# The branch and output products of the first mixer as three fp32r passes with split weights

## What was changed

The products of brA, brB, brC and out become three fp32r passes. The weights are handled in 24 units of eight tiles a layer (two blocks of brA or brB, one of brC or out). ScalarE copies a unit's high part to a buffer of two units; VectorE writes the difference over the weights in the ring slot itself. Both happen two units ahead, at steps put into the common list; the first two units are split among the state-space steps. The inputs are split once each: the attention outputs after the fourth "cb" step, the state-space output in four pairs, the merged rows one by one. The high pass of a block waits for the high part of its unit and the third pass for the low part. The squares of x for the next norm are taken by ScalarE block by block during the out products, no longer in a loop behind them, and several scratch buffers share space to make room.

```diff
...
+AHEAD = 2
+def split_units(steps):
+    units = []
+    for s in steps:
+        if s[0] == "branch":
+            if s[1] in ("brA", "brB") and s[2] % 2:
+                units[-1].append(s[1:])
+            else:
+                units.append([s[1:]])
+    return units
...
+def with_splits(steps, units):
+    early = {0: ("y", "", 3), 1: ("y", "", 4)}
+    after = {early[u]: [] for u in early}
+    for u in range(len(units)):
+        at = early[u] if u < AHEAD else ("proj" if units[u - AHEAD][-1][0] == "gate" else "branch", *units[u - AHEAD][-1])
+        after[at] = after.get(at, []) + [("wsplit", "", u)]
+    for at, step in [(("cb", "", 3), ("ysplit", "", 0)), (("y", "", 2), ("xsplit", "", 0)), (("y", "", 4), ("xsplit", "", 1)),
+                     (("y", "", 6), ("xsplit", "", 2)), (("branch", "brB", 3), ("xsplit", "", 3))] \
+            + [(("branch", "brC", min(k + 1, KD - 1)), ("msplit", "", k)) for k in range(KD)]:
+        after[at] = after.get(at, []) + [step]
+    return [s for step in steps for s in [step] + after.get(step, [])]
...
+SPACE = 131 * 256
+XC_AT, Y_AT, MERGED_AT, HIGH_AT = 9 * T, 49 * T, 73 * T + 8, 98 * T + 96
+LOW1 = [("xc_low", XC_AT, 8 * T), ("y_low", Y_AT, 8 * T), ("merged_low", MERGED_AT, 8 * T),
+        ("w_high", HIGH_AT, AHEAD * UNIT), ("y_high", HIGH_AT + 8 * T, 8 * T), ("xc_high", HIGH_AT + 16 * T, 8 * T),
+        ("merged_high", HIGH_AT + 24 * T, 8 * T)]
...
-        ring = sb("ring", [P, RING, SLOT])
+        with nc.sbuf_tensor("ring", [P, RING, SLOT], F32) as ring:
+            pass
+        ring_low = sb("ring_low", [P, RING, SLOT], F32R)
...
+            def weights_free(eng, n):
+                if n >= AHEAD:
+                    eng.wait_ge(S("tiles_used"), USED1[units[n - AHEAD][-1]][0])
+            def weights_low(dve, n):
+                for i, (g, c0, cols, at) in enumerate(pieces(unit_tiles[n], base)):
+                    dve.wait_ge(high_sem(n), high_count(n) + i + 1)
+                    dve.tensor_tensor(ring_low[:, g % RING, c0:c0 + cols], ring[:, g % RING, c0:c0 + cols],
+                                      w_high[:, n % AHEAD, at:at + cols], ALU.subtract).then_inc(S("w_low"), 1)
+            def split_product(pe, b, ps, high, low):
+                n, (t0, t1) = unit_of[b], TILES1[b]
+                first = b in (("out", 0), ("gate", 8))
+                pe.wait_ge(high_sem(n), high_count(n) + made(n))
+                if b == ("brA", 0):
+                    pe.wait_ge(S("y_low"), 2)
+                if b == ("brC", 0):
+                    pe.wait_ge(S("xc_low"), 4)
+                wide = range(t1 - t0)
+                order = [(p_, k) for p_ in range(3) for k in wide] if b != ("out", 0) else \
+                    [(p_, k) for k in wide for p_ in range(3)]
+                waited = False
+                for i, (p_, k) in enumerate(order):
+                    if p_ == 2 and not waited:
+                        pe.wait_ge(S("w_low"), low_count(n) + made(n))
+                        waited = True
+                    if first and p_ < 2:
+                        name = ("m_" if b[0] == "out" else "h_") + ("low" if p_ else "high")
+                        pe.wait_ge(S(name), k + 1)
+                    c0 = (t0 + k - unit_tiles[n][0]) * P
+                    g, r0 = (base + (t0 + k) // TPS) % RING, (t0 + k) % TPS * P
+                    w_ = ring_low[:, g, r0:r0 + P] if p_ == 2 else w_high[:, n % AHEAD, c0:c0 + P]
+                    m = pe.matmul(ps, w_, (low if p_ == 1 else high)[:, k, :], start=i == 0, stop=i == len(order) - 1)
+                m.then_inc(S("tiles_used"), USED1[b][1])
...
+                        if (kind, j) in unit_of:
+                            high, low = {"brA": lambda: (y_high[:, 0:4, :], y_low[:, 0:4, :]),
+                                         "brB": lambda: (y_high[:, 4:8, :], y_low[:, 4:8, :]),
+                                         "brC": lambda: (xc_high, xc_low),
+                                         "out": lambda: (merged_high, merged_low)}[kind]()
+                            split_product(pe, (kind, j), ps[:, 0:T], high, low)
+                            if kind == "out" and j >= 2:
+                                next_sum(pe, "b", j - 2)
+                            continue
...
-                            if kind == "out" and j == 0:
-                                pe.wait_ge(S("merged"), 8 + k + 1)
...
+            def square_of_x(act, j):
+                act.wait_ge(S("br_free"), br_index["out", j] + 1)
+                act.activation(h[:, j, :], x[:, j, :], ACT.Square).then_inc(S("b_next_squares"), 1)
...
+                    elif step == "wsplit" and not by_pool(j):
+                        weights_free(act, j)
+                        for g, c0, cols, at in pieces(unit_tiles[j], base):
+                            act.wait_ge(full[g % RING], 16 * (g // RING + 1))
+                            act.activation(w_high[:, j % AHEAD, at:at + cols], ring[:, g % RING, c0:c0 + cols],
+                                           ACT.Copy).then_inc(high_sem(j), 1)
+                    elif step == "ysplit":
+                        for n, src in enumerate((ya, yb)):
+                            act.activation(flat(y_high[:, 4 * n:4 * n + 4, :]), flat(src),
+                                           ACT.Copy).then_inc(S("y_high"), 1)
+                    elif step == "xsplit":
+                        norm_ready(act, ("ssm", j))
+                        act.activation(flat(xc_high[:, 2 * j:2 * j + 2, :]), flat(xc[:, 2 * j:2 * j + 2, :]),
+                                       ACT.Copy).then_inc(S("xc_high"), 1)
+                    elif step == "msplit":
+                        act.wait_ge(S("merged"), KD + j + 1)
+                        act.activation(merged_high[:, j, :], merged[:, j, :], ACT.Copy).then_inc(S("m_high"), 1)
...
-                        if j == 0:
-                            act.preload_act_table_set("natural_log_exp_and_others")
+                        act.preload_act_table_set("natural_log_exp_and_others")
+                    elif step == "branch" and kind == "out" and j:
+                        square_of_x(act, j - 1)
...
+                    elif step == "wsplit":
+                        weights_low(dve, j)
+                    elif step == "ysplit":
+                        for n, src in enumerate((ya, yb)):
+                            dve.wait_ge(S("y_high"), n + 1)
+                            dve.tensor_tensor(flat(y_low[:, 4 * n:4 * n + 4, :]), flat(src),
+                                              flat(y_high[:, 4 * n:4 * n + 4, :]), ALU.subtract).then_inc(S("y_low"), 1)
+                    elif step == "xsplit":
+                        dve.wait_ge(S("xc_high"), j + 1)
+                        pair = slice(2 * j, 2 * j + 2)
+                        dve.tensor_tensor(flat(xc_low[:, pair, :]), flat(xc[:, pair, :]), flat(xc_high[:, pair, :]),
+                                          ALU.subtract).then_inc(S("xc_low"), 1)
+                    elif step == "msplit":
+                        dve.wait_ge(S("m_high"), j + 1)
+                        dve.tensor_tensor(merged_low[:, j, :], merged[:, j, :], merged_high[:, j, :],
+                                          ALU.subtract).then_inc(S("m_low"), 1)
...
-            xt, bmt, xw = cut(2048, (2, 1024)), cut(512), cut(1024)
+            xt = cut(2048, (2, 1024))
+            assert used["at"] == MERGED_AT, used["at"]
+            merged = cut(8 * T, (8, T))
+            bmt, xw = flat(merged[:, 0:2, :]), flat(merged[:, 2:6, :])
             prev, cbm = cut(1024, (4, T)), cut(1024, (4, T))
             seg, ec, cme = cut(1024, (2, 2, T)), cut(512, (2, 2, P)), cut(512, (2, 2, P))
-            merged, tmp = cut(2048, (8, T)), cut(512, (2, T))
-            dt, dtt, cs, wend, na, dcol = cut(T), cut(T), cut(T), cut(T), cut(1), cut(80)
+            cs, na, dcol = cut(T), cut(1), cut(80)
+            dt, dtt = [flat(cme[:, n, :, :]) for n in range(2)]
+            wend, tmp = flat(ec[:, 0, :, :]), seg[:, 0, :, :]
+            assert used["at"] <= HIGH_AT, used["at"]
...
-                    steps_act(act, Engine(act, "act"), STEPS1B)
-                    act.preload_act_table_set("natural_log_exp_and_others")
-                    next_squares(act, "b", lambda j: (S("br_free"), br_index["out", j] + 1))
+                    steps_act(act, Engine(act, "act"), plan.b)
+                    square_of_x(act, KD - 1)
+                    act.wait_ge(S("b_next_squares"), KD)
...
```

More of the change, by code:

```diff
@@ L235, in __init__ @@
         self.a = steps1a(layer)
-        order = self.a + STEPS1B
+        self.units = split_units(STEPS1B)
+        self.b = with_splits(STEPS1B, self.units)
+        order = self.a + self.b
         self.mix = [(kind, j, j if step == "pad" else WIDTH.get(kind, 8)) for step, kind, j in order
@@ L312, in build, with open_work @@
         work = {}
-        def open_work():
+        def open_work(low_views=()):
```

(73 more changed lines are left out.)

## What the kernel has to compute

```python
for l in range(DEPTH):
    ...
    proj = h @ w_in[l]
    ...                    # two attentions (ya, yb: 512 wide), one state-space mixer (ys: 1024 wide)
    ga, gb, gc = jnp.split(jax.nn.sigmoid(gates), 3, axis=-1)
    merged = ga * (ya @ w_branch_a[l]) + gb * (yb @ w_branch_b[l]) + gc * (ys @ w_branch_c[l])
    x = x + g_m * (merged @ w_out[l])

    h = _rmsnorm(x, norm_ffn[l]) * (1 + sc_f) + sh_f
    u = _causal_dwconv(h @ ffn_w_up[l], ffn_conv_w[l], ffn_conv_b[l])
    ua, uv = jnp.split(u, 2, axis=-1)
    x = x + g_f * ((jax.nn.silu(ua) * uv) @ ffn_w_down[l])
```

## Where the time went without the edit

| | |
|---|---|
| time, median of 3 runs | 2521.34 us (2517.33 to 2521.93) |
| profiled execution: its time, its span | 2522.0 us, 2520.1 us |
| TensorE matmul busy | 2358.9 us, 94% |
| VectorE busy | 1469.4 us, 58% |
| ScalarE busy | 1031.2 us, 41% |
| GpSimd busy | 52.6 us, 2% |
| mean granted TensorE clock | 0.963 |

### Profiler output for the unedited kernel

The page is one execution under the profiler, slowest core; times in us unless marked ns, Lnnn a source line. Parts: engine busy times, 40 slices in busy tenths (PEclk is TensorE's granted clock), DMA queues, the critical chain, the costliest instruction groups (busy, mean ns, idle before and its releaser), DMA issues. The chain is left out here.

```text
span 2520.1 us, 36502 instructions
## 1 busy us (share of the span) xinstructions
PE 2358.9 (94%) x13590; PEld 1997.1 (79%) x13590; DVE 1469.4 (58%) x2785; ACT 1031.2 (41%) x1824; POOL 52.6 (2%) x73
## 2 busy tenths in 40 slices
PE   6989988999999999989999999988999999978998
PEld 3656776889976677778999899856998899856997
DVE  4796605167643563232766766763766766763765
ACT  2222333145533334231555554434554554434554
POOL 0000000100000000011000000000000000000000
PEclk8999999999999999999999999979999999979999
DMA  8754222444545522224455455212554455213552
GB/s 312 258 209 166 101 101 75 151 150 180 193 153 215 211 101 101 101 101 152 176 186 188 168 191 189 95 51 100 202 198 150 151 200 189 94 43 112 199 189 92
DMA packets 37535, 390.11 MB, mean 155 GB/s; under 512 B 4416, under 2 KB 5056, under 8 KB 5952
## 3 DMA queue, kind: packets, MB, share of 16 engines
q1 hardware_dynamic: 37440, 388.87, 41.8%
HBM read 387.80 MB, written 1.05 MB: 154 GB/s over the span
## 5 line engine op out<-in xcount | busy, mean ns | idle before, releaser
L1152 PE MATMUL bank<-h,ring 128*128 128x256 f32 x2048 | 479.2, 390 | 13.1 <-ACT h L988 8.1
L1152 PEld LDWEIGHTS bank<-h,ring 128*128 128x128 f32 x2048 | 390.8, 194 | 104.6 <-issue 27.9
L633 DVE TENSOR_TENSOR ffn_w_lo<-ring,ffn_w_hi 128x2048 fp32r<-128x2048 f32 x126 | 288.8, 2292 | 165.6 <-ACT ffn_w_hi L582 165.5
L503 PE MATMUL bank<-ffn_hh,ffn_w_hi 128*128 128x512 f32 x1408 | 362.6, 399 | 13.1 <-DVE ffn_hh L763 9.0
L503 PEld LDWEIGHTS bank<-ffn_hh,ffn_w_hi 128*128 128x128 f32 x1408 | 257.2, 191 | 66.4 <-issue 9.2
L555 PE MATMUL bank<-ffn_g_hi,ffn_w_hi 128*128 128x256 f32 x1056 | 299.4, 284 | 6.2 <-DVE ffn_g_lo L678 6.1
L555 PE MATMUL bank<-ffn_g_lo,ffn_w_hi 128*128 128x256 f32 x1056 | 298.8, 283 | 0.0
L555 PE MATMUL bank<-ffn_g_hi,ffn_w_lo 128*128 128x256 f32 x1056 | 298.8, 283 | 0.0
L582 ACT ACTIVATE ffn_w_hi<-ring 128x2048 fp32r<-128x2048 f32 x126 | 240.0, 1905 | 0.8
L555 PEld LDWEIGHTS bank<-ffn_g_hi,ffn_w_hi 128*128 128x128 f32 x1056 | 202.7, 192 | 7.5 <-issue 7.4
L1152 PE MATMUL bank<-work,ring 128*128 128x256 f32 (+1 forms) x880 | 202.4, 385 | 0.4 <-DVE work L1547 0.4
(11 more groups left out here) (252 smaller groups left out, 2879.5 us busy)
## 6 DMA issues: line engine op xcount, KB each, us to landing
ring<-w_in SPq DMA_DIRECT2D x244, 1536.0 KB, 6.4
x<-x_in SPq DMA_DIRECT2D x1, 1024.0 KB, 15.4
mem<-mem_in SPq DMA_DIRECT2D x1, 1024.0 KB, 4.7
y_out<-x SPq DMA_DIRECT2D x4, 256.0 KB, 2.5
con<-con_in SPq DMA_DIRECT2D x1, 801.0 KB, 7.1
par<-par_in SPq DMA_DIRECT2D x2, 302.0 KB, 15.7
work<-pos_in SPq DMA_DIRECT2D x2, 128.0 KB, 6.0
par<-par_in SPq DMA_DIRECT2D x2, 76.0 KB, 5.4
```

What stands on the lines that cost most here:

```text
L503: pe.matmul(up_out(j, half, False), w_hi[:, j % 2, c0:c0 + P], hh[:, k, :, :], start=k == 0, stop=False)
L633: dve.tensor_tensor(w_lo[:, j % 2, UP], ring[:, (base + j) % RING, UP], w_hi[:, j % 2, UP], ALU.subtract).then_inc(S(tag + "_up_lo"), 1)
L1152: m = pe.matmul(ps[0:m_rows, 0:T], tile(t0 + k, base)[:, 0:m_rows], rhs, start=k == 0, stop=k == len(src) - 1 and kind != "uk")
```

## A guess before measuring

The prediction took TensorE to bound the changed stage: 28 us off its products, less 8 us where splits don't hide, leaves a gain of 20 and 2501 us, range 2494 to 2512.

## On the chip

New time over old: 0.9973, so close to no change.

The changed kernel takes 2514.41 us (median of 13 runs, 2506.70 to 2515.67); the kernel before took 2521.18 us beside it (13 runs, 2515.84 to 2522.97). The ratio is 0.9973, with a 95% interval of 0.9966 to 0.9980: faster by 6.8 us, or 0.27%. The forecast was 2501 us.

A forecast was written before the change was run, and what follows sets the result against it.

The forecast's parts named there:

- The gain on TensorE: Branch and output products, both layers: a tile falls from 0.434 to 0.360 us, 28 us over 384 tiles.
- The cost of the splits in the steady part: Steady part of the products: splits of 1.04 us on ScalarE and 1.22 on VectorE hide under units of 2.88 us.
- The output products have one wait: First output product: waits for merged rows to pass ScalarE, then VectorE behind a weight split, about 1 us per layer.
- The places where splits don't hide: Second branch, first output product and state-space steps: together 8 us for both layers, leaving a gain of 20.
- Splits among the state-space steps: State-space steps: splits placed there delay their chain by up to 1 us.
- sigmoids in front of the split on ScalarE: Second branch: sigmoids and table loads precede the last units' splits; 1.5 to 2.5 us of TensorE waiting per layer.

## Review

### Why the prediction was wrong

The direction was right; 20 us of gain were forecast and 6.8 came, and 2514.41 us lies outside the range of 2494 to 2512.

**The gain on TensorE: right, slightly low.** Forecast: a tile falls from 0.434 to 0.360 us, 28 us over 384 tiles. Measured: 0.353 us in blocks of eight tiles, 31 us at that rate.

**The cost of the splits in the steady part: right.** In the third branch TensorE runs 22.6 us for 64 tiles without a wait, though ScalarE and VectorE split a weight unit within every 2.83 us. The output products have one wait, 0.5 us at the first of them, where 1 was forecast.

**The places where splits don't hide: the failed step.** The prediction said "Splits among the state-space steps delay their chain by up to 1 us" per layer, and in all 8 us of waiting for both layers. Measured in the two traces:

- Ahead of the products, where TensorE has the same matmuls as before, each layer took 89.7 and 88.3 us instead of 84.2: 4 to 5 us lost, not 1. VectorE's 2.36 us of subtracting the attention outputs stood right in front of the first decay step, and TensorE waited 1.46 us; the first weight split stretched a GpSimd multiply from 0.72 to 1.64 us on the way to a norm sum, for 0.92 us more.
- In the second branch TensorE waited 3.1 us a layer, where 1.5 to 2.5 was forecast. The cause named, sigmoids in front of the split on ScalarE, holds for 2.33 of them; the other 0.80 stayed when the sigmoids were moved: VectorE empties the bank behind a norm, and two blocks of 1.44 us instead of 1.73 cover less of it.
- The clock was not in the sum at all. Behind the wait of 1.46 us it stood near half for eight us in both layers, behind the wait of 1.90 us for 3.4 us, in the first layer only. Ahead of the products TensorE was busy for 75.63 and 74.30 us with the matmuls that had taken it 72.59 and 72.58: 4.8 us lost to the clock. In the second branch a wait of 2.32 us in the second layer was followed by another 1.7 us of lost clock, and the same wait in the first layer, 2.33 us, by none.

The sum as the traces have it, for this stretch of both layers: TensorE's busy time in the product part fell by 27.1 us, its busy time ahead of it rose by 4.8, and its idle time rose by 12.0 (45.0 us against 33.0; the waits named give 2 x (1.46 + 0.92 + 3.1 + 0.5)). That leaves 10.3, as measured. The 27.1 us are 4 less than the 31 of the rate: 1.7 are the half clock just named, and the rest isn't traced. So some 6.5 us went to the clock, where the forecast had nothing, and 12 to waits, where it had 8.

**The main cause, shown by runs:** most of the missing gain was lost where splits were put in front of work that TensorE was about to wait for, and to the half clock that followed. Moving three steps in the list, with no work taken away (the attention outputs' split from behind the fourth to behind the first cb step, the first weight split one y step earlier, the last sigmoids behind the sixth block of the second branch), gave 2501.30 us, ratio to before 0.9925 (0.9912 to 0.9939), against 2514.41 us and 0.9973. Its stretch took 341.8 us, against 355.3 as changed and 365.6 before: 13.5 of the 20.7 us that the changed stretch was short of the 31. Waits of 2.7 us a layer stayed in its product part, where the kernel before had 0.4. The first move alone gave 2507.41 us; with it the wait of 1.46 us was gone, the eight us behind it ran at the full clock, and the part ahead of the products was 3.2 us shorter in each layer.

**What stays open.** What brings the half clock: it is not the length of a wait alone, as 2.33 us passed without it where 1.46 us never did, it also came without a wait (3.4 us of it in the second layer of the kernel before), and a stretch that was removed at one place was in part replaced at another. So its share of the loss, 6.5 us, is measured, and its tie to a single wait is shown only for the one of 1.46 us, behind which it lasted eight us. How the traces fit the medians: the whole changed kernel was 11.4 us shorter in its trace, 10.3 of them in this stretch, but 6.8 by the medians; with the three moves the trace was 26.4 us shorter, 23.8 of them in the stretch, and the medians 20.4. Both of these traces are of faster executions than their medians, and one trace of each kernel can't tell where the longer executions lost time. From the second layer's feed-forward stage to the end, where the instructions are the same, the changed kernel's trace took 1330.5 us and the one before 1328.7. The single moves don't add up exactly either: 7, 4 and 6 us by the medians against 13 together, within what intervals of 3 to 4 us allow, and 4.9, 1.8 and 3.2 us by the stretch in the traces against 13.5 together. The passes without any split were not tried, and neither were the squares and the shared buffers by themselves; the last wait before the feed-forward stage is 4.5 us in both traces, so they show no cost there.

### What to carry to other kernels

Work that hides by its engine's busy share does not hide by its place: before putting a step into an in-order queue, look for what stands behind it there, and whether another engine is at that moment waiting, or about to wait, for it. When a product gets shorter, the steps that had just fitted under it (emptying its bank, here) become waits; check the slack of each, not the mean. Price a new wait on TensorE at about twice its length if the trace shows half-clock stretches behind waits of that size (taking away 1.46 us gave 3.2 here), and try the free change first: the same work at other places of the list was worth twice the change itself.

### What the runs showed of the hardware

**Short waits, long half-clock stretches.** In the changed kernel a TensorE wait of 1.46 us was followed by eight us at a granted clock of 0.55 to 0.59, although the engine was busy without a gap in them; with only the split moved that caused the wait, the same matmuls ran at 1.00 in both layers. The time lost at the half clock (3.4 us) was more than twice the wait. It came in both layers of the three traces that have this wait. Taking the wait away gave back only half of that, 1.7 us a layer, as half-clock stretches elsewhere grew or appeared. Nor does the half clock need a wait: at the same place of the second layer the kernel before, and the kernel with all three moves, had one of 3.4 us behind the small state-space matmuls, with TensorE busy throughout. Not every short wait does it, and the length doesn't decide: in the changed kernel's first layer a wait of 0.98 us some 16 us later had the clock at 1.00 around it and 1.90 us were followed by 3.4 us at 0.50; in its second layer 1.90 us were followed by the full clock. A wait of 2.33 us in the first layer cost no clock, one of 2.32 us in the second cost 1.7 us.

**GpSimd beside VectorE.** A 128x256 multiply of GpSimd took 0.72 us alone and 1.64 us beside a subtraction of two SBUF tensors on VectorE that took 1.22 us; when the subtraction was moved, the slow multiply moved with it. The Trainium skill, GPSIMD Engine Reference, section Specifications, says that GpSimd shares its SBUF interfaces with VectorE and contends with its instructions that have two SBUF inputs; the traces agree, and put a price on it.

**Table loads.** A table load of ScalarE took 1.28 us and the first sigmoid started 0.01 us behind it, the load itself 0.02 us behind the operation before. The Trainium skill, ScalarE: Activation LUTs, section What ACT_TABLE_LOAD costs, gives 1283 ns for the load, which agrees, and 1380 ns of drain on top, which these preloaded tables don't show.
